# Gate table of a product-key expert layer: the weighed one-hot made in one VectorE operation per token

**Trace summary.** The page is one execution under the profiler, slowest core; times in us unless marked ns, Lnnn a source line. Parts: engine busy times, 40 slices in busy tenths (PEclk is TensorE's granted clock), DMA queues, the critical chain, the costliest instruction groups (busy, mean ns, idle before and its releaser), DMA issues. The chain is left out here.

```text
span 2610.0 us, 26901 instructions
## 1 busy us (share of the span) xinstructions
PE 2421.7 (93%) x10289; PEld 1765.2 (68%) x10289; DVE 1398.1 (54%) x2491; ACT 738.3 (28%) x1319; POOL 396.8 (15%) x305
## 2 busy tenths in 40 slices
PE   7999899799999988988989999999995999987989
PEld 4467666687555555656668888889994898875444
DVE  1235423336987967465367777766676523346021
ACT  1134412222110134435233333333333322221010
POOL 1100000000233324132121111123330000023000
PEclk9999999999999999999989999999997899986999
DMA  4220032212777767787899999977772222120210
GB/s 179 92 81 17 9 129 98 96 65 77 242 249 251 244 205 240 232 262 220 263 359 309 314 312 309 311 259 277 274 258 101 101 97 97 49 105 3 78 65 32
DMA packets 181808, 454.45 MB, mean 174 GB/s; under 512 B 15536, under 2 KB 105904, under 8 KB 174896
## 3 DMA queue, kind: packets, MB, share of 16 engines
q1 hardware_dynamic: 144816, 318.49, 36.2%
q0 software_dynamic: 36864, 134.23, 14.9%
HBM read 406.33 MB, written 46.33 MB: 173 GB/s over the span
## 5 line engine op out<-in xcount | busy, mean ns | idle before, releaser
L722 PE MATMUL bank<-XT,ur 128*128 128x384 f32 x1552 | 523.1, 494 | 30.9 <-DMA ur<-in_u 30.9
L722 PEld LDWEIGHTS bank<-XT,ur 128*128 128x128 f32 x1552 | 293.5, 193 | 234.4 <-DMA ur<-in_u 43.6
L1224 PE MATMUL bank<-Vh,Hh 128*128 128x512 f32 x768 | 300.3, 391 | 12.7 <-DVE Vl L1273 12.4
L1226 PE MATMUL bank<-Vh,Hl 128*128 128x512 f32 x768 | 300.4, 391 | 0.0
L1225 PE MATMUL bank<-Vl,Hh 128*128 128x512 f32 x768 | 300.3, 391 | 0.0
L757 POOL DMA_INDIRECT ring_c<-in_v,gidx x128 | 148.0, 1156 | 501.6 <-DVE x_res L769 390.2
L1273 DVE TENSOR_TENSOR Vl<-Vr,Vh 128x1024 fp32r<-128x1024 f32 x128 | 156.8, 1225 | 116.6 <-ACT Vh L1247 116.5
L1247 ACT ACTIVATE Vh<-Vr 128x1024 fp32r<-128x1024 f32 x128 | 135.5, 1059 | 250.3 <-PE bank L1226 222.2
L1224 PEld LDWEIGHTS bank<-Vh,Hh 128*128 128x128 f32 x768 | 144.8, 189 | 43.4 <-issue 13.0
L1053 DVE TENSOR_TENSOR hot<-tab_sb,ijg 128x1024 f32<-128x1024 f32 x96 | 113.0, 1218 | 105.5 <-PE bank L1079 98.9
L731 ACT ACTIVATE ar<-bank 128x384 f32<-128x384 f32 x97 | 47.5, 490 | 428.0 <-PE bank L722 428.0
(11 more groups left out here) (305 smaller groups left out, 4173.9 us busy)
## 6 DMA issues: line engine op xcount, KB each, us to landing
ur<-in_u SPq DMA_DIRECT2D x128, 512.0 KB, 3.5
Vr<-in_v SPq DMA_DIRECT2D x128, 512.0 KB, 5.2
W<-in_w_stream SPq DMA_DIRECT2D x27, 2048.0 KB, 7.7
gates<-stage SPq DMA_DIRECT2D x48, 512.0 KB, 6.3
Gr<-gates SPq DMA_DIRECT2D x128, 192.0 KB
early<-ar SPq DMA_DIRECT2D x97, 192.0 KB
A<-early SPq DMA_DIRECT2D x97, 192.0 KB
w_raw<-in_w_mixer SPq DMA_DIRECT2D x14, 1024.0 KB, 4.9
```

The source lines that it names most:

```text
L722: mm = pe.matmul(c.bank[bank + r][:, 0:DN], c.ur[:, r, k * P:(k + 1) * P], c.XT[:, k, 0:DN], start=k == 0, stop=k == KT - 1)
L1224: pe.matmul(ps, Hh[r][:, tok], Vh[r][:, cut], start=n == 0, stop=False)
L1226: mm = pe.matmul(ps, Hl[r][:, tok], Vh[r][:, cut], start=False, stop=n == PK - 1)
```

**Old kernel.**

| | before |
|---|---|
| median of 3 runs | 2608.36 us |
| the profiled execution | 2611.84 us, span 2610.0 us, mean granted TensorE clock 0.964 |
| busy: PE, DVE, ACT, POOL | 2421.7, 1398.1, 738.3, 396.8 us |
| one-hot compares, L1053, VectorE | 96 of 1218 ns, 113.0 us |
| weighing, L1093, ScalarE | 288 of 389 ns, 89.4 us |
| table matmuls, L1079, TensorE | 101.5 us busy, 32.1 us idle before them, for the one-hots of ScalarE |
| dots, L762, VectorE | one a step, 1218 ns |

**Reference program.**

```python
idx = jnp.take_along_axis(cand_i, best_pos, axis=-1)   # i * 128 + j
gate = jax.nn.softmax(best_s, axis=-1)
...
uc = u[ic]
act = jnp.einsum("cd,ced->ce", xc, uc).astype(jnp.float32)
hid = (jax.nn.gelu(act, approximate=False) * gc).astype(xc.dtype)
return jnp.einsum("ce,ced->cd", hid, v[ic])
```

**Patch.** The compare for j stays one operation of 1024 elements. The compare for i becomes eight operations of 128 elements, one per token, and each of them also multiplies by the gate: it compares the row of 0 to 127 with one per-partition scalar and multiplies with a second. ScalarE's weighing, VectorE's weighing and VectorE's wait for its own compares are gone, and TensorE waits for VectorE alone.

```diff
-                for half in (1, 0):
-                    dve.tensor_tensor(hot[half][r][:], mid(c.iota, S), bc(ijg[:, half, tok:tok + S], P), ALU.is_equal).then_inc(hot_made, 1)
-                dve.wait_ge(hot_made, 2 * j + 2)
-                part = hot[0][r][:, ON_ACT:]
-                dve.tensor_tensor(part, part, bc(ijg[:, 2, tok + ON_ACT:tok + S], P), ALU.mult).then_inc(weighed_d, 1)
+                dve.tensor_tensor(hot[1][r][:], mid(c.iota, S), bc(ijg[:, 1, tok:tok + S], P), ALU.is_equal).then_inc(hot_made, 1)
+                for k in range(S):
+                    at, gate = (ijg[:, row, tok + k:tok + k + 1] for row in (0, 2))
+                    last = dve.tensor_scalar(hot[0][r][:, k], c.iota, at, gate, ALU.is_equal, ALU.mult)
+                last.then_inc(weighed, 1)
                 gat.dot(dve, s)
...
-                    pe.wait_ge(weighed_a, j + 1)
-                    pe.wait_ge(weighed_d, j + 1)
+                    pe.wait_ge(hot_made, j + 1)
+                    pe.wait_ge(weighed, j + 1)
...
-            def weigh(j):
-
-                act.wait_ge(hot_made, 2 * j + 2)
-                for k in range(ON_ACT):
-                    one = hot[0][j % 2][:, k]
-                    last = act.activation(one, one, ACT.Copy, scale=ijg[:, 2, j * S + k:j * S + k + 1])
-                last.then_inc(weighed_a, 1)
-
...
-                weigh(tt * NSL)
...
-                    if s + 1 < NSL:
-                        weigh(j + 1)
```

More of the change, by code:

```diff
@@ L1031, in phase_gates @@
     NSL = P // S
-    ON_ACT = 6
     EB = 4
@@ L1039, in phase_gates @@
         gat.buffers(ctx, "ring_b")
-        hot_made, weighed_a, weighed_d, built, copied, stored = signals(
-            nc, ctx, "hot_made weighed_a weighed_d built copied stored")
+        hot_made, weighed, built, copied, stored = signals(nc, ctx, "hot_made weighed built copied stored")
         block = ctx.enter_context(nc.Block())
```

**After the run.** About level: a run takes 0.44% more time than it did.

The kernel after takes 2619.24 us (median of 8 runs) against 2608.15 us before (median of 8): the ratio is 1.0044, 95% interval 1.0023 to 1.0064. It is slower by about 11 us, a small difference whose interval lies clear of 1. The mean granted TensorE clock of the profiled runs is the same, 0.965 against 0.964.

What follows compares the result with a forecast made beforehand. VectorE was taken to bound the gate-table loop, its step unchanged at 1.55 us off and 1.55 us on. 2608.4 - 4.5 (table ends) - 2 (wait) gave about 2602 us, range 2595 to 2626 us.

Steps and rivals of the forecast that it cites:

- VectorE sets the pace of the loop: Gate-table loop: VectorE has no gap in a 3.87 us step of eight tokens, in all but about two steps per table.
- 1.55 us come off VectorE in each step: Gate-table step: one 1024-element compare, about 1.17 us, and VectorE's weighing with its wait, 0.38 us, go.
- Each new operation takes 0.19 us: Eight new 128-element operations: 0.26 us each from PSUM with one scalar, less 66 ns; 1.55 us, so step length stays.
- The correction for SBUF: New operations: reading SBUF instead of PSUM saves a quarter of 262 ns, 66 ns each.
- The strongest way to the other side: New operations: second scalar about 0.06 us more, or no fast SBUF read; step 4.33, about 2624 us; slower side 0.33.
- 1.5 us are won per table: Each table's end: compares to first matmul shrink from 4.30 to 2.8 us; 4.5 us over three tables.
- 2 us more from a wait that goes: Three table loops: removing the wait before VectorE's share of the weighing was allowed 2 us of gain.

**Why the prediction was wrong.**

The main cause of the slowdown is the second per-partition scalar (an operand with one value for each partition) in the eight new operations. In all but the first steps of each table loop VectorE has no idle time, so its work per step sets the step. The change took 1.6 us of it off and put 2.05 us on, and the step went from 3.87 to 4.33 us. With the gate replaced by a constant, so that the same eight operations read one such scalar, they took 1.57 us, the step was back at 3.86 us, and the kernel took 2598.18 us instead of 2619.24 us, 8 us under the kernel before (2606.24 us beside it; ratio 0.9956, 95% interval 0.994 to 0.9972).

- *VectorE sets the pace of the loop.* Right. With no, one and two per-partition scalars in the eight operations the step was 3.47, 3.86 and 4.33 us, and the kernel took 2580.5, 2598.2 and 2619.2 us.
- *1.55 us come off VectorE in each step.* Right to 0.05 us. Before, 2.73 us passed from a step's first compare to its dot product (990.70 to 993.43 us); of these the compare for j, which stays, takes 1.13 us, so 1.60 us went. With one scalar, eight operations of 1.57 us in their place gave a step of 3.86 us, that of before.
- *Each new operation takes 0.19 us, from an operation with one per-partition scalar less the gain of reading SBUF.* This is the step that failed: it took the price of one scalar for an operation that reads two, and the operation took 0.256 us. The correction for SBUF was right: with one scalar the operations took 0.196 us each. But each scalar is paid for: 217, 280 and 338 ns of duration with none, one and two, 0.149, 0.196 and 0.256 us from one to the next. Eight times the missing 0.06 us is the 0.48 us by which the step grew over the one with one scalar; over 14 steps in each of the three loops that is 20.2 us, and the loops of those two kernels differ by 20.3 us. Outside the loops the kernel with two scalars gained 1.8 us on the other, so their phases (from the first compare of the tables to the first matmul behind them) differ by 18.5 us.
- *The strongest way to the other side: a second scalar as dear as the first, a step of 4.33 us, 2624 us.* This is what came, to the hundredth in the step. It was named and given too little weight: no row before showed two scalars, and rows that were there showed that one is not free, 750 ns against 692 for 512 elements from PSUM by the same line of the program, with a scalar and without:

```profile
L244 DVE TENSOR_SCALAR XT<-bank,cols_sb 128x512 f32<-128x512 f32 x12 | 9.0, 750 | 11.5 <-PE bank L224 11.3
...
L244 DVE TENSOR_SCALAR XT<-bank 128x512 f32<-128x512 f32 x4 | 2.8, 692 | 4.1 <-PE bank L224 4.1
```

- *1.5 us are won per table because ScalarE's weighing leaves the way to its end, 4.5 us in all, and 2 us more from a wait that goes.* The direction was right, the size too small. With the weighing left out of the kernel before and nothing else changed, the phase became 8.6 us shorter, 8.2 us of it in the second and third loop with the stretches before them. What was missing is their heads: there TensorE waited 2.32 us for a weighing that ScalarE's program order put behind the Gelu of the stretch before, and that wait goes too. Some 1.5 us of the 8.6 are TensorE's clock in one execution: behind that wait it was granted 0.55 at the head of the second loop (mostly its lower level, 1.2 GHz), and 16 matmuls took 3.53 us, where the third loop's took 2.05 us at 1.00. The wait of VectorE that goes gave next to nothing: with one scalar the step is only 0.01 to 0.02 us shorter than before. Because the wins were 8.5 us and not 4.5, and 1.8 us more came back outside the loops, the kernel ended at 2619 us and not at the 2624 us of the other side.

The sum as the runs give it: 18.5 us for the second scalar less 8.5 us for what the change wins with one scalar, 10.0 us in the phase, against 9.95 us read from the two traces and 11 us in the medians. Another thing that could have grown are the waits of TensorE for the loads of u. They are 17.1 us both in the kernel after and in the one with a single scalar, and so explain nothing of the difference between them; in the kernel before they were 14.7 us, and why they grew by 2.4 us is not shown.

The Trainium skill, in "VectorE: DVE Perf Modes", section "Mode 2×_2P — use both read ports for one tensor", says that an operation with one tensor source in SBUF reads through two ports and so gives two results a cycle even in fp32. The runs agree with the rate: 66 ns for 128 more elements is 0.52 ns each, where the two-tensor operations of this loop need (1218 - 425) / 768 = 1.03 ns each (1024 elements in 1218 ns, 256 in 425 ns); which ports are read no run shows. The Trainium skill, on the same page in the section "The TRN2 errata — SBUF-src ops pay a fixed extra latency per instruction", says that such operations pay a fixed latency per instruction and advises tiles of 512 elements or more. The trace agrees in kind: of the 0.256 us of each new operation only 66 ns go with its elements. The rest is paid eight times, and 0.107 us of it (0.256 - 0.149) is the two scalars.

**What to carry to other kernels.**

Fusing a compare and a product into one small operation saves a pass over the elements but pays per instruction and per per-partition scalar; at 128 elements these fixed parts are three quarters of the price, so count the scalars of the operation you take as a model. On the engine that sets the pace, compare what is taken off with what is put on to a few hundredths of a microsecond a step, since 0.06 us in one small operation decided the sign here. Work taken from an engine that is not the limit can still win at the heads of loops: look there for waits that its program order causes.

**What was not expected of the hardware.**

A per-partition scalar lengthened a 128-element fp32 operation of VectorE by about 60 ns (217, 280, 338 ns with none, one, two), and the second was paid on top of the first; from one start to the next the two added 0.047 and 0.060 us. A second arithmetic operation in the same instruction added nothing: a compare alone and a compare with a constant product both let the next start after 0.20 us. Durations in the trace are not occupancy: the compare alone, behind an operation of 256 elements, showed 362 ns and yet took 0.20 us of the engine's time.
